# The overflow blocks of a mixture of experts, placed in pairs behind every fourth expert

## What was changed

The order of blocks was 0, 1, O0, 2, 3, O1, ..., 12, 13, O6, 14, 15 (O are overflow blocks). It becomes 0, 1, 2, 3, O0, O1, 4, 5, 6, 7, O2, O3, 8, 9, 10, 11, O4, O5, 12, 13, 14, 15, O6.

```diff
@@ -167,8 +167,8 @@
     order = []
     for n in range(E_N):
         order.append(n)
-        if n % 2 and n // 2 < N_OVER:
-            order.append(E_N + n // 2)
+        if n % 4 == 3:
+            order += [E_N + o for o in (n // 2 - 1, n // 2) if o < N_OVER]
     return order
```

## The program it belongs to

```python
def grouped_moe(x2d, w_router, router_bias, w_gate, w_up, w_down):
    ...
    xb = x_pad[buf_tok].reshape(n_blocks, EXPERT_BLOCK, D)      # EXPERT_BLOCK = 128, D = 1024

    def expert_block(args):
        xblk, e = args
        h = jax.nn.silu(xblk @ w_gate[e]) * (xblk @ w_up[e])
        return h @ w_down[e]

    yb = lax.map(expert_block, (xb, blk_expert))
    y = yb.reshape(P, D) * buf_gate[:, None]
    return jax.ops.segment_sum(y, buf_tok, num_segments=T + 1)[:T]
```

## The kernel as it stood

| what | value |
|---|---|
| median of 3 runs | 3606.29 us |
| the profiled execution's own time | 3610.05 us |
| its span | 3608.5 us |
| PE busy | 3242.2 us (90%) |
| DVE, ACT, POOL busy | 43%, 22%, 24% |
| gate and up products (line 1888), PE | 452.2 us, 1024 instructions |
| down products (line 1907), PE | 226.3 us, 512 instructions |
| DMA over the span, mean | 131 GB/s |
| 900 to 1000 us, inside the experts of the first layer | PE busy 100.00 us, granted clock 1.00, DMA share 0.89, 325 GB/s |

### Profiler output for the unedited kernel

The page is one execution under the profiler, slowest core; times in us unless marked ns, Lnnn a source line. Parts: engine busy times, 40 slices in busy tenths (PEclk is TensorE's granted clock), DMA queues, the critical chain, the costliest instruction groups (busy, mean ns, idle before and its releaser), DMA issues. The chain is left out here.

```text
span 3608.5 us, 37604 instructions
## 1 busy us (share of the span) xinstructions
PE 3242.2 (90%) x14416; PEld 2277.8 (63%) x14416; DVE 1563.1 (43%) x2659; ACT 797.8 (22%) x1760; POOL 856.7 (24%) x528
## 2 busy tenths in 40 slices
PE   6979999969999798999998799958789889789997
PEld 5848767734444585776666344426567667578886
DVE  4574712331111566476645011134677522465552
ACT  3362211021111245322222111111222111211100
POOL 4314122310000430401003100013344322244342
PEclk9989999989999898999999899978889889999998
DMA  3242222138887120132232788842101121112221
GB/s 145 74 195 78 86 82 82 64 134 321 322 324 279 70 94 24 47 117 100 99 123 94 266 322 324 322 159 84 62 25 47 49 94 70 70 50 91 94 85 55
DMA packets 50374, 471.17 MB, mean 131 GB/s; under 512 B 5712, under 2 KB 6096, under 8 KB 26512
## 3 DMA queue, kind: packets, MB, share of 16 engines
q1 hardware_dynamic: 26784, 378.70, 28.9%
q0 software_dynamic: 20816, 76.03, 5.3%
q10 hardware_dynamic: 2592, 13.93, 1.0%
HBM read 507.70 MB, written 63.70 MB: 158 GB/s over the span
## 5 line engine op out<-in xcount | busy, mean ns | idle before, releaser
L597 PE MATMUL bank<-B,ring 128*128 128x256 f32 x4336 | 957.8, 381 | 36.3 <-PEq L2111 10.0
L597 PEld LDWEIGHTS bank<-B,ring 128*128 128x128 f32 x4336 | 828.2, 191 | 163.3 <-issue 47.8
L1888 PE MATMUL bank<-ring,B 128*128 128x512 f32 x1024 | 452.2, 600 | 1.8 <-issue 1.6
L581 POOL TENSOR_TENSOR ring<-ring 128x1024 f32<-128x1024 f32 x58 | 148.7, 2563 | 1278.6 <-DMA ring<-in_w_static 360.1
L725 ACT ACTIVATE B<-bank 128x256 f32<-128x256 f32 x356 | 136.1, 384 | 1009.3 <-PE bank L597 983.3
L597 PE MATMUL bank<-XT,ring 128*128 128x256 f32 x1344 | 310.7, 386 | 43.5 <-PEq L813 28.7
L1888 PEld LDWEIGHTS bank<-ring,B 128*128 128x128 f32 x1024 | 193.9, 192 | 237.8 <-issue 235.6
L597 PEld LDWEIGHTS bank<-XT,ring 128*128 128x128 f32 x1344 | 260.1, 194 | 85.9 <-issue 49.9
L506 PE MATMUL bank<-B,ring 128*128 128x512 f32 x704 | 307.3, 596 | 2.0 <-issue 2.0
L1958 DVE TENSOR_TENSOR B<-B,bank 128x512 f32<-128x512 f32 x46 | 31.6, 687 | 492.2 <-PE bank L1888 480.1
L506 PEld LDWEIGHTS bank<-B,ring 128*128 128x128 f32 x704 | 134.5, 191 | 164.4 <-issue 163.5
(11 more groups left out here) (478 smaller groups left out, 4059.3 us busy)
## 6 DMA issues: line engine op xcount, KB each, us to landing
ring<-in_w_expert SPq DMA_DIRECT2D x96, 2048.0 KB, 8.9
ring<-in_w_static SPq DMA_DIRECT2D x79, 2048.0 KB, 7.7
B<-in_w_expert SPq DMA_DIRECT2D x42, 2048.0 KB
slots_y<-B POOLq DMA_DIRECT2D x53, 512.0 KB, 27.0
B<-slots_x POOLq DMA_DIRECT2D x46, 512.0 KB
slots_x<-B POOLq DMA_DIRECT2D x23, 512.0 KB, 15.9
ring<-s_tables SPq DMA_DIRECT2D x4, 2048.0 KB, 8.5
s_tables<-tmp POOLq DMA_DIRECT2D x8, 512.0 KB, 3.8
```

Of the source, the lines that this page charges most:

```text
L581: pool.tensor_tensor(s(0), w(1, 0), w(1, 1), ALU.add).then_inc(made.up(), 1)
L597: ins = pe.matmul(out, left, right, start=start and k == 0, stop=k == 3, skip_group_check=not start)
L1888: ins = pe.matmul(bank[:, :], xbT[q % 2][:, k, :], slot[:, k, :], start=k == 0, stop=k == KT - 1)
```

## Measured

Slower: a run takes 0.89% more time than it did.

The kernel became slower: 3643.62 us (median of 6 runs, 3630.95 to 3650.78) against 3611.81 us of the kernel before (6 runs on the same chip). The ratio is 1.0089, 95% interval 1.0068 to 1.0109: 31.8 us. The prediction had the direction and the place, and half of the size: 3621 us, at most 3640.

A forecast was written before the change was run, and what follows sets the result against it. TensorE was taken to set the pace in the experts and never idle; added waits of about 2.7 us a pair, 16 us for six, led to a forecast of 3621 us, range 3608 to 3640 (slower by over 0.2%: 0.74).

The forecast's parts named there:

- six waits for the next expert's weights: At each of three pairs per layer, TensorE waits 2 to 3 us for the next expert's late gate piece.
- the change could only add waits: Experts on TensorE: no product or signal goes, all seven empty blocks still pass; two waits added at each of six pairs.
- the next expert's weights are held up: SyncE's order: expert 4's gate piece goes some 15 us later plus 1.65 us for two issues, landing about 8.6 us after.
- the uncovered copies of the pipeline: ACT's 1.09 us row copy, once covered by a 7.0 us down product: 1 to 2 us, mostly under the weights' wait.
- about 2.7 us a pair: Weights' wait and pipeline copies together at each pair on TensorE, 16 us for six pairs.
- the lone empty block at the end of a layer is neutral: O6, moved behind expert 15 at the end of a layer, was to be neutral.
- the rival that moving it there gains some 4 us per layer: Weights land in time, copies hide, O6 behind expert 15 shortens layer ends some 4 us: 3598 us; faster by over 0.2%: 0.06.
- DMA might not catch up after the pauses: DMA engines, at share 0.89, might not catch up after the pauses; then the loss is more than 16 us.

## Looking back

### Why the prediction was right in kind and half in size

The main cause of the 31.8 us: in SyncE's fixed order the weights of the second empty block of a pair stand ahead of the next expert's, and SyncE may issue them only when TensorE has passed the first empty block. That is so although neither block is used and nothing is loaded for them. The next expert's gate weights were issued at 895.44 us, 20 us after their slot was free, the DMA share fell from 0.83 to 0.11, and TensorE, which had had no gap here, waited. It is shown from both sides. With the pairs kept on TensorE and only the second block's pieces put behind the next expert's, the kernel took 3609.88 us against 3612.8 before, a ratio of 0.9998 (0.9977 to 1.0018). With the old order on TensorE and only those pieces put forward, it took 3655.0 us against 3612.8, a ratio of 1.0136.

One stretch shows it more closely than the medians: that from the first gate product of the experts to the first transposes of the stage's end, in both layers of the profiled executions. It took 764.1 us before and 793.7 after, 29.7 us more. With the pairs kept and those pieces put behind the next expert's it took 765.1, with the old order and those pieces put forward 808.0. So the new order on TensorE, the ends of the layers included, costs about 1 us in all.

The wait on the issuing side is also what the Trainium skill leads one to look for: in DMA: Bandwidth & Descriptors, section "Anatomy of one DMA — SWDGE (gpsimd) path", it says that DMA engines wait for no semaphores and that "any semaphore wait happens on the issuing sequencer before dispatch". The trace agrees for SyncE's queue: 75.7 us of waits on the empty blocks' signals in the first layer, and none such before.

Where the time went, in both layers together, from the profiled executions:

| term | predicted | measured |
|---|---|---|
| six waits for the next expert's weights | 2 to 3 us each | 17.2 us, 2.56 to 3.18 us each |
| slower products after them | none | 461.9 - 452.2 = 9.7 us; at the single places 1.4 to 2.9 us |
| wait for VectorE inside the pair | mostly under the wait for weights | 2.5 us, 0.4 us each |
| sum | 16 us | 29.4 us; the stage grew by 29.7, the medians by 31.8 |

Point by point:

- That the change could only add waits, because all empty blocks still pass: right. The same 1024 and 512 instructions of products run.
- That the next expert's weights are held up for some 15 us plus the issues, and land 2 to 3 us late: right in the wait, but by luck, through two errors that cancelled. At the first pair it took 5.5 us from TensorE's signals for the first empty block (889.93 us) to the issue of the gate piece (895.44 us), not about 2: SyncE needed 3.76 us for three pieces that load nothing, and the prediction counted 1.65 us for two. On the other side TensorE had 10.7 us of work left (889.93 to 900.59) and not 8.5, and the piece landed in 7.7 us (895.44 to 903.14), not 8.6.
- That the uncovered copies of the pipeline fall mostly under the same wait: nearly. ACT's copy does, and with the weights in time it was no wait at all. The wait of 0.43 us for VectorE, ahead of the second empty block's hidden values, comes before the wait for weights has begun, and adds to what TensorE stands idle. With the weights in time it was still there, 2.5 us in all, and too small to be seen in the total.
- The sum, "about 2.7 us a pair", 16 us for six (with the 3606.29 us of the kernel before that makes 3622, a little above the 3621 forecast): this is the step that failed. It priced a wait at its own length, and put the products after it at nothing. Each wait made them slower as well: gate and up of the next expert took 15.40 to 16.85 us where 13.97 is usual. Of the 13.4 us that the sum lacks, 9.7 are this term; the waits for weights and VectorE, 19.7 us in all against 16, are the other 3.7. With three idle 512-column matmuls put in the wait, they took 14.00 us at the first pair, the granted clock in that stretch was 1.00 and not 0.63, and the kernel took 3630.37 us, 13 us less than the change (9.5 us less in the stretch above), though the weights came no earlier.
- That the lone empty block at the end of a layer is neutral, and the rival that moving it there gains some 4 us per layer: neither quite. From expert 13's gate products to the first transposes of the stage's end it took 87.51 us after (1112.74 to 1200.25) and 88.29 before (1092.38 to 1180.67) in the first layer, 91.67 and 93.71 in the second. That is a gain of 0.8 and 2.0 us, too little to turn the result.
- That DMA might not catch up after the pauses: it did. It ran at 0.99 to 1.03 for the pieces after the wait, and there were six waits for weights, one per pair, and no more.

Looked at in stretches of half a microsecond, the granted clock around a wait stands at 1.00 or at 0.50, TensorE's two levels of 2.4 and 1.2 GHz, and the matmuls after a wait show both: 1193 ns for the slowest at the second pair, 592 ns usual. The Trainium skill, TensorE: Matmul & The Clock Gate, section "What's actually happening", puts it as "the default state is throttled, and activity releases the throttle"; the trace agrees, with a mean of 0.63 granted after 3 us of waiting and 1.00 where the wait was filled.

### What to carry to other kernels

In this kernel SyncE, which issues prefetches in one fixed order, stopped at its first unmet wait, and a piece that turned out unused waited like any other (up to 21.7 us). So a change of the order in which work is done also has to be followed through the issue order, asking for each wait when its release comes. Here the order on TensorE cost nothing measurable in the total (ratio 0.9998) and the order of issue cost 31.8 us; putting pieces whose slot comes free late behind those whose slot is already free took all of it back. A wait on TensorE should be priced with the products after it, which here added 1.4 to 2.9 us to about 3 us of wait.

### What was not expected of the hardware

The loss of clock falls mostly on the work after the wait, not on the wait. At the first pair (wait up to 903.14 us) and at the last the granted clock was still 1.00 when the products began, and fell 0.7 to 0.9 us later; at the other four it fell 0.1 to 1.0 us before they began, as at the third (wait up to 1095.68). Short stretches of the kernel after, granted clock in the third column from the right:

```profile
903.60:904.00 0.40, 0.40 (x2) 0.19 (x1) 0.00 (x0) 0.00 (x0) 0.00 (x0) 1.00 0.92 389
904.50:905.00 0.50, 0.50 (x2) 0.02 (x1) 0.00 (x0) 0.00 (x0) 0.00 (x0) 0.50 0.91 385
1095.00:1095.50 0.50, 0.00 (x0) 0.00 (x0) 0.00 (x0) 0.00 (x0) 0.00 (x0) 0.66 1.00 410
```

The loss hardly depended on the length of the wait. After waits of 2.56 to 3.18 us the products of the next expert took 15.40 to 16.85 us, and after 4.88 to 5.63 us (old order, pieces put forward) 15.46 to 16.63.

The DMAs of empty blocks, which move no data, still took SyncE about 1.25 us each (3.76 us for three), and they stood in front of a transfer that TensorE was waiting for.
